# A streaming encoder layer on 8 cores: the order of the first tiles' work

### What is the reference?

```python
h = _rmsnorm(x, norm_g)
a, g_a, u, v, g_b, r_a, r_b = split(h @ w_in)            # widths 512 x 5, 1024 x 2
pa = (trailing mean of a over 2/4/8/16 frames - a), per group @ w_pool, * pool_scale
y_a = (silu(g_a) * pa) @ w_a
y_b = (silu(g_b) * u * (W_s @ layernorm(v) + b_s)) @ w_b
out = x + (sigmoid(r_a) * y_a + sigmoid(r_b) * y_b) @ w_o
y = _rmsnorm(out, final_g)       # also returned: last 15 rows of a, layernorm(v) of the sample
```

### What was edited?

- `norm_g` comes as one row of 4 KB and is spread over the partitions by TensorE (a product with ones) and copied by VectorE.
- The identity matrix and the 13 columns come in one transfer (`pack`). The bias row, the spatial weights and the halo rows `xh` go to SyncE's queue, behind x.
- The work on `invc` that needs the columns is done later, after the last normalisation, with fewer small writes ahead.
- The transposes of a block stand ahead of the `v` product of the block before it; `v` is normalised on VectorE in place of ScalarE; two gate products of the first tile (`eb0`, `eb1`) are put between the `v` products.
- The transposes that write out the sample's pooling state stand behind the third merge block of the first tile.

```diff
@@ -135,8 +135,7 @@
     cp_d = din("cp", [60, DP])
-    cols_d = din("vecs", [P, 13])
-    ident_d = din("ident", [P, P])
+    pack_d = din("pack", [P, P + 13])
     ng_d = din("norm_g", [1, D])
@@ -174,11 +173,12 @@
         B2 = sb("B2", [P, 4, P], F32)
-        identf = sb("identf", [P, P], F32)
+        pack = sb("packs", [P, P + 16], F32)
+        identf = pack[:, 0:P]
         identb = sb("identb", [P, P], BF16)
         ones = sb("ones", [P, P], F32)
-        cols = sb("cols", [P, 16], F32)
-        row0 = sb("row0", [1, DP], F32)
+        cols = pack[:, P:P + 16]
+        ibase = sb("ibase", [P, H], F32)
         invc = sb("invc", [P, 4, H], F32)
@@ -200,6 +200,8 @@
 
+        row0 = Wof[0:1, 3584:4096]
+        grow = mgf[0:1, 1024:2048]
         S = Sched(nc, st)
@@ -383,12 +385,16 @@
                                                     op0=ALU.mult, op1=ALU.mult), [kmv, krs], [knm])
-            S.add("act", lambda e: e.activation(out=t.n[:, s, :], in_=bank[:, :], func=AF.Identity,
-                                                scale=rstd, bias=nmr), [bk, krs, knm], [t.kn[s]])
+            if dve:
+                S.add("dve", lambda e: e.tensor_scalar(out=t.n[:, s, :], in0=bank[:, :], scalar1=rstd, scalar2=nmr,
+                                                       op0=ALU.mult, op1=ALU.add), [bk, krs, knm], [t.kn[s]])
+            else:
+                S.add("act", lambda e: e.activation(out=t.n[:, s, :], in_=bank[:, :], func=AF.Identity,
+                                                    scale=rstd, bias=nmr), [bk, krs, knm], [t.kn[s]])
             if t.sample:
...
                 S.add("act", lambda e: e.activation(out=n32, in_=bank[:, :], func=AF.Identity,
-                                                    scale=rstd, bias=nmr), [bk, krs, knm, "wo_x"], [kn32])
+                                                    scale=rstd, bias=nmr), [bk, krs, knm, "wo_x", t.kn[s]], [kn32])
                 t.n32.append((s, n32, kn32))
@@ -459,14 +465,23 @@
 
-        def gb_group(t, g):
-            bank, bk = win_group(t, C_GB + g * P)
+        def gb_mm(t, g):
+            return win_group(t, C_GB + g * P)
+
+        def gb_act(t, bank, bk):
             sg, ksg = next_tmp()
             S.add("act", lambda e: e.activation(out=sg[:, 0:t.T], in_=bank[:, 0:t.T], func=AF.Silu), [bk], [ksg])
+            return sg, ksg
+
+        def gb_u(t, g, sg, ksg):
             bank2, bk2 = win_group(t, C_U + g * P)
...
             return g, sg, ksg
+
+        def gb_group(t, g, early):
+            sg = early[(t, g)] if (t, g) in early else gb_act(t, *gb_mm(t, g))
+            return gb_u(t, g, *sg)
 
@@ -630,43 +645,48 @@
 
-        def invc_steps():
-            S.add("dve", lambda e: e.memset(invc[:, :, :], 0.0), [], ["invc"])
-            for g, w in enumerate(WINDOWS):
-                for i in range(w - 1):
-                    S.add("dve", lambda e, g=g, i=i, w=w: e.memset(invc[:, g, i:i + 1], 1.0 / (i + 1) - 1.0 / w),
-                          [], ["invc"])
+        def invc_base():
+            for i in range(H):
+                S.add("dve", lambda e, i=i: e.memset(ibase[:, i:i + 1], 1.0 / (i + 1)), [], [("ib", i)])
 
...
                 S.add("dve", lambda e, g=g, w=w: e.tensor_scalar(
+                    out=invc[:, g, :], in0=ibase[:, :], scalar1=-1.0 / w, scalar2=0.0, op0=ALU.add, op1=ALU.max),
+                    [("ib", i) for i in range(H)], [("invc", g)])
+            for g, w in enumerate(WINDOWS):
+                S.add("dve", lambda e, g=g, w=w: e.tensor_scalar(
                     out=invc[:, g, :], in0=invc[:, g, :], scalar1=first_col, scalar2=1.0 / w,
-                    op0=ALU.mult, op1=ALU.add), ["cols"], ["invc"])
+                    op0=ALU.mult, op1=ALU.add), ["cols", ("invc", g)], [("invc", g)])
 
...
         t0, t1 = tiles[0], tiles[1]
-        dma("act", g_row[:, :], ng_d.partition_broadcast(P), [], ["g_row"], "c")
+        dma("act", grow, ng_d[:, :], [], ["grow"] + kmg[4:8], "c")
         x0 = [load_x_sub(t0, 0)]
...
         load_win(C_V + 256)
-        dma("act", identf[:, :], ident_d[:, :], [], ["identf"], "c")
-        dma("act", row0[:, :], bs_d[:, :], [], ["row0"], "c")
-        dma("act", cols[:, 0:13], cols_d[:, :], [], ["cols"], "c")
+        dma("act", pack[:, 0:P + 13], pack_d[:, :], [], ["identf", "cols"], "c")
         S.add("dve", lambda e: e.memset(ones[:, :], 1.0), [], ["ones"])
...
         S.add("act", lambda e: e.activation(out=warm, in_=ones[:, 0:1], func=AF.Square), ["ones"], [kwarm])
+        for _ in range(4):
+            bankw, bkw = next_ps()
+            S.add("pe", lambda e, bankw=bankw: e.matmul(out=bankw[:, 0:P], lhsT=ones[:, :], rhs=ones[:, :], start=True,
+                                                        stop=True), ["ones"], [bkw])
+        invc_base()
         S.add("dve", lambda e: e.memset(WT32v[64:128, :, 0:64], 0.0), [], kW32)
         S.add("dve", lambda e: e.memset(WS32, 0.0), [], kS32)
-        load_spatial("act")
 
...
         kx["h"] = (Wof[:, 1024:2048], "wo_h")
+        dma("sp", kx["s1"][0], xs_d[P:2 * P, :], [], ["wo_x"], "c", "loadx")
+        dma("sp", row0, bs_d[:, :], [], ["row0"], "c")
+        load_spatial("sp")
+        load_spatial_s("sp")
         dma("sp", kx["h"][0][0:H, :], xh_d[:, :], [], ["wo_h"], "c", "loadxh")
-        dma("sp", kx["s1"][0], xs_d[P:2 * P, :], [], ["wo_x"], "c", "loadx")
-        load_spatial_s("sp")
         load_tails()
@@ -674,7 +694,7 @@
             order += [C_RA + i * 256, C_RB + i * 256, ("Wa", i), ("Wb", i)]
-        kwo = [["wo_x", "wo_h", ("wo_n", 0), ("wo_n", 1)], ["wo_g", "wo_b", "wo_c"] + [("cpt", i) for i in range(4)]]
+        kwo = [["wo_x", "wo_h", ("wo_n", 0), ("wo_n", 1)], ["wo_g", "wo_b", "wo_c", "row0"] + [("cpt", i) for i in range(4)]]
 
@@ -686,19 +706,23 @@
 
-        invc_steps()
-        make_invc()
-        S.add("dve", lambda e: e.tensor_copy(out=identb[:, :], in_=identf[:, :]), ["identf"], ["identb"])
-        spread_bs()
+        for h in range(2):
+            bankg, bkg = next_ps()
+            S.add("pe", lambda e, h=h, bankg=bankg: e.matmul(out=bankg[:, :], lhsT=ones[0:1, :],
+                                                             rhs=grow[:, h * 512:(h + 1) * 512],
+                                                             start=True, stop=True), ["grow", "ones"] + kmg[4:8],
+                  [bkg])
+            S.add("dve", lambda e, h=h, bankg=bankg: e.tensor_copy(out=g_row[:, h * 512:(h + 1) * 512],
+                                                                   in_=bankg[:, :]), [bkg], [("g_row", h)])
 
...
 
-        def start_scale(i):
+        def start_square(i):
             pk = prep_square(xk[i])
             load_weights(1)
-            return prep_scale(pk)
+            return pk
 
@@ -711,47 +735,47 @@
         def start_norm(i):
-            v_norm(*subs[i], *vb[i])
-
-        c = start_xpose(0, start_scale(0))
-        xi = start_scale(1)
-        c()
-        start_v(0, 0)
-        c = start_xpose(1, xi)
-        xi = start_scale(2)
-        c()
-        start_v(1, 0)
-        c = start_xpose(2, xi)
-        xi = start_scale(3)
-        c()
-        start_v(2, 0)
+            v_norm(*subs[i], *vb[i], True)
+
+        early = {}
+        pk = start_square(0)
+        S.add("act", lambda e: e.activation(out=identb[:, :], in_=identf, func=AF.Copy), ["identf"], ["identb"])
+        c = start_xpose(0, prep_scale(pk))
+        for i in range(1, 4):
+            xi = prep_scale(start_square(i))
+            c()
+            c = start_xpose(i, xi)
+            start_v(i - 1, 0)
         for i in range(3):
             start_v(i, 1)
-        c = start_xpose(3, xi)
-        xi = start_scale(4)
+        xi = prep_scale(start_square(4))
         c()
         start_norm(0)
+        c = start_xpose(4, xi)
         start_v(3)
-        c = start_xpose(4, xi)
-        xih = prep_scale(prep_square("h", H))
-        xi = start_scale(5)
+        xi = prep_scale(start_square(5))
         c()
         start_norm(1)
+        c = start_xpose(5, xi)
+        eb0 = gb_mm(t0, 0)
+        start_norm(2)
+        c()
+        start_v(4)
+        eb1 = gb_mm(t0, 1)
+        start_norm(3)
+        start_v(5)
         load_weights(1)
-        ch = transpose_pe(xih, hTh[:, :, :], "hTh", H)
-        start_v(4)
-        c = start_xpose(5, xi)
+        ch = transpose_pe(prep_scale(prep_square("h", H)), hTh[:, :, :], "hTh", H)
         ch()
-        c()
-        start_norm(2)
-        load_weights(1)
-        start_v(5)
-        start_norm(3)
-        load_weights(1)
+        early[(t0, 0)] = gb_act(t0, *eb0)
+        early[(t0, 1)] = gb_act(t0, *eb1)
+        start_norm(4)
+        start_norm(5)
+        load_weights(2)
+        spread_bs()
         setup_spatial()
         spread_tails()
-        start_norm(4)
-        start_norm(5)
+        make_invc()
         load_weights(len(order))
@@ -791,7 +815,7 @@
 
-        def stage_M(t, nxt, nx, mid=()):
```

(26 more changed lines are left out.)

### What did one profiled run look like?

How to read it: one execution, slowest core, us unless ns; L and a number is a source line. 1 busy time by engine, 2 the same in 40 slices (tenths; PEclk the granted TensorE clock), 3 DMA queues, 4 the chain that set the end, 5 groups by cost and what they waited for, 6 DMA issues and landing times.

```text
span 853.6 us, 13029 instructions; the slowest of 8 cores (849.1 to 853.6 us)
## 1 busy us (share of the span) xinstructions
PE 799.6 (94%) x4020; PEld 387.0 (45%) x4020; DVE 491.9 (58%) x813; ACT 275.0 (32%) x459; POOL 111.2 (13%) x277
## 2 busy tenths in 40 slices
PE   0669969999899999999999999999999999999996
PEld 0536534764444444444444444444444444444442
DVE  1336844565765585647655675557554765467445
ACT  1432322423242333324242424333332423242322
POOL 1246000213010200011010201020002101120001
PEclk9989989999999999999999999999999999999999
DMA  8959990166104050234114230505022501320202
GB/s 193 198 86 141 173 233 4 8 192 206 41 13 127 35 173 1 50 99 148 50 36 114 85 114 13 136 27 172 1 56 94 182 16 38 111 99 1 101 0 99
DMA packets 51235, 78.26 MB, mean 92 GB/s; under 512 B 33416, under 2 KB 33544, under 8 KB 50912
## 3 DMA queue, kind: packets, MB, share of 16 engines
q1 hardware_dynamic: 45822, 62.87, 23.9%
q0 software_dynamic: 4560, 13.76, 10.2%
q10 hardware_dynamic: 786, 0.80, 0.5%
HBM read 65.34 MB, written 18.50 MB: 98 GB/s over the span
## 4 chain that ended last, share of the span: by engine, by line
PE 78%; DVE 11%; issue 5%; ACT 2%; DMA 2%; POOL 1%; DVEq 0%; ACTq 0%; POOLq 0%
PE ps L351 61%; PE ps L524 14%; DVE tmp L432 6%; DMA cols<-vecs 2%; PE ps L372 2%; DVE pa L439 1%; PE ps L479 1%; DVE fa L457 1%; ACT junk L540 1%; DVE carry L450 1%; POOL stats L299 1%; DVE tmp L421 0%; DVE xr L536 0%; ACT hT L335 0%; PE ps L331 0%
## 5 line engine op out<-in xcount | busy, mean ns | idle before, releaser
L351 PE MATMUL ps<-hT,Win 128*128 128x512 bf16 (+1 forms) x2304 | 493.3, 368 | 1.0 <-ACT Wo L390 1.0
L351 PEld LDWEIGHTS ps<-hT,Win 128*128 128x128 bf16 x2304 | 224.3, 98 | 239.9 <-issue 3.2
L511 DVE TENSOR_TENSOR tmp<-ps,tmp 128x512 f32<-128x512 f32 (+1 forms) x72 | 47.6, 662 | 140.6 <-PE ps L351 135.7
L297 POOL TENSOR_SCALAR stats<-stats 128x1 f32<-128x1 f32 (+1 forms) x103 | 22.1, 214 | 703.0 <-ACT junk L307 372.5
L524 PE MATMUL ps<-Wo,mg 128*128 128x512 bf16 x512 | 111.8, 379 | 0.0
L503 ACT ACTIVATE tmp<-ps 128x512 f32<-128x512 f32 (+1 forms) x72 | 41.3, 573 | 146.5 <-PE ps L351 142.0
L524 PEld LDWEIGHTS ps<-Wo,mg 128*128 128x128 bf16 x512 | 50.1, 98 | 60.2
L536 DVE TENSOR_TENSOR xr<-ps,xr 128x512 f32<-128x512 f32 x68 | 46.8, 690 | 45.8 <-PE ps L524 41.4
L351 PE MATMUL ps<-fa,Wa 128*128 128x512 bf16 x256 | 65.7, 379 | 0.9 <-DVE fa L457 0.9
L351 PE MATMUL ps<-s_bf,Wb 128*128 128x512 bf16 x256 | 65.7, 379 | 0.0
L432 DVE TENSOR_TENSOR tmp<-tmp 128x512 f32<-128x512 f32 (+9 forms) x90 | 60.2, 669 | 9.4
(11 more groups left out here) (91 smaller groups left out, 498.8 us busy)
## 6 DMA issues: line engine op xcount, KB each, us to landing
xr<-xp SPq DMA_DIRECT2D x64, 512.0 KB, 8.1
yp<-xr SPq DMA_DIRECT2D x32, 512.0 KB, 2.7
Win<-w_in POOLq DMA_DIRECT2D x18, 512.0 KB, 13.7
Wo<-w_o POOLq DMA_DIRECT2D x2, 1024.0 KB, 28.7
xr<-xs SPq DMA_DIRECT2D x3, 512.0 KB, 9.3
Wa<-w_a POOLq DMA_DIRECT2D x4, 256.0 KB, 25.3
Wb<-w_b POOLq DMA_DIRECT2D x4, 256.0 KB, 26.1
ys<-xr SPq DMA_DIRECT2D x2, 512.0 KB, 3.2
```

What stands on the lines that cost most here:

```text
L351: ins = e.matmul(out=bank[:, 0:cols_n], lhsT=l, rhs=r, start=(i == 0), stop=(i == n - 1))
L511: S.add("dve", lambda e: e.tensor_tensor(out=sa[:, 0:T], in0=ya[:, 0:T], in1=sa[:, 0:T], op=ALU.mult), [kya, ksa], [ksa])
```

### How long did it take before?

| | |
|---|---|
| time, median of 3 runs (lowest to highest) | 855.53 us (854.79 to 855.79) |
| time of the profiled execution | 855.18 us |
| its span, slowest core | 853.6 us |
| spans of the 8 cores | 849.1 to 853.6 us |
| TensorE (PE) busy | 799.6 us, 94% |
| VectorE (DVE) busy | 491.9 us, 58% |
| ScalarE (ACT) busy | 275.0 us, 32% |
| GpSimd (POOL) busy | 111.2 us, 13% |
| chain that ended last | PE 78%, DVE 11%, issue 5%, ACT 2%, DMA 2% |
| PE busy in 0 to 20, 20 to 40, 40 to 60 us | 2.04, 12.62, 12.19 us |
| PE busy in 60 to 80, 80 to 100, 100 to 120 us | 18.96, 19.44, 12.23 us |

### What was expected?

The prediction took the kernel as bound by TensorE (94% busy), though waiting where the change acts. Start 17 us, state transposes 4 and gate products 1 to 2 summed to 22 us, so 834 us, range 826 to 845.

### What happened to the run time?

New time over old: 0.9832, so faster.

| | before | changed |
|---|---|---|
| time, median | 855.43 us | 841.15 us |
| ratio, 95% interval | | 0.9832 [0.9812, 0.9851] |
| span of the slowest core; of all cores | 853.6; 849.1 to 853.6 us | 839.0; 835.6 to 839.0 us |
| TensorE busy, share | 799.6 us, 94% | 803.9 us, 96% |
| VectorE, ScalarE busy | 491.9, 275.0 us | 496.7, 271.1 us |

The kernel is faster by 1.7%, about 14 us.

A forecast was written before the change was run, and what follows sets the result against it.

The forecast's parts named there:

- the sum: Whole kernel: start 17 us, state transposes 4 us, gate products 1 to 2 us; together 22 us, so 834 us.
- The start: First stage: first scaling at 11 us instead of 22.02, v ends near 39 us instead of 56.5; 17 us gained.
- All on the path: First stage: all 17 us by which v ends sooner shorten the kernel, since TensorE is nearly full afterwards.
- the way to the other side: After v: xh, bias row, spatial weights queued behind x land 25 us late, giving 859 us; chance of slower 0.04.
- Normalising on VectorE: counted as nothing: First stage: normalising v on VectorE costs VectorE time but frees ScalarE's queue; counted as nothing.
- the other two terms: After the start: moving the state transposes, 4 us, and pulling the gate matmuls ahead, 1 to 2 us.
- The state transposes: Merge stage: moving them removes VectorE's 5.74 us wait, but the last pooling group needs the same work; 4 us.
- The gate products: First stage: gate matmuls pulled ahead fill gaps, worth 1 to 2 us.

### Why was the prediction right, and where its sum was too large?

I forecast 834 us, between 826 and 845; measured were 841.15 us. Direction and range held, the gain was 14 us where the sum said 22.

**The main cause.** The gain is time in which TensorE no longer stands idle, nearly all of it at the start: it was busy for 77.5 of the first 120 us before and for 96.9 after, and over the span it stood for 853.6 - 799.6 = 54.0 us before and for 839.0 - 803.9 = 35.1 us after. Three parts of the change were measured. The constants alone (`norm_g` as one row, the identity and the columns in one transfer, the `invc` work on the columns later), put into the kernel before, took it to 851.5 us, a gain of 4.3 us; that kernel's own order cost it some, and no run shows how much. With the state transposes put back the changed kernel took 846.3 us: their move is worth 4.7 us. With the gate products put back it took 845.3 us: they are worth 4.0 us. Together these are 13.0 of 14.4 us. The interval of each gain reaches about 1.5 us to either side, so the three are not told apart in size. Not tried alone were the order of the transposes and the `v` products, and four products with ones that the change puts at the head of TensorE's list.

**The start: its times right, within three microseconds.** I said that the wait for the columns held the first scaling, that it would then follow its square near 11 us, that x would set the pace from there, its sixth block landing near 30 us, and that `v` would end near 39 us. The scaling starts at 8.52 us in place of 22.02, the sixth block lands at 4.18 + 24.6 = 28.8 us with ScalarE's square waiting for it, and `v` ends at 40.30 in place of 56.53 us: 16.2 us sooner, against 17 forecast.

**"All on the path": wrong, and the main error.** I counted all 17 us of the start as gained, since TensorE is nearly full afterwards. Taken alone the constants gave 4.3 us, and the two parts judged below (4.7 and 4.0 us) leave 5.7 of the 14.4 us for the start and all the rest. Of the 16.2 us by which `v` ended sooner, and with the gate products' work also gone from the next stage, only 68.51 - 58.23 = 10.3 us were left at the first spatial product. TensorE stands 6.60 us for the transposes of the halo rows `xh` and then runs at the lower clock, where the two set-up products (the spread bias row and the sums of the spatial weights) take 2.05 + 2.08 us; at the upper level they took 1.10 + 1.13. The late `xh` is the way to the other side that I had named, `xh` queued behind all of x, at a small size: it was issued at 9.81 us in place of 3.81 and landed at 42.97, 2.7 us after `v` had ended. But it is not all: with `xh` fetched early alone the kernel took 840.0 us, not clear of the change, and the first spatial product came no sooner (median of the eight cores 56.83 us, against 56.86).

**"Normalising on VectorE: counted as nothing": wrong where `xh` comes early.** It holds VectorE's list while GpSimd works out the root, 1.6 to 1.95 us in each block, with `xh` behind it, so that the transposes of an early `xh` began only 1 us sooner. With the normalisation back on ScalarE as well the kernel took 836.1 us, 5.4 us better than the change by the ratios, and a gain of 19.8 us against the 22 of the sum. Less than half of what this brought to the first stage is the ends of the two waits: the transposes of `xh` began 1.6 us sooner than in the changed kernel. The rest is a step that my sum did not have, the clock: TensorE's wait before them was 0.6 us or less on six of the eight cores in place of 5.8 to 6.6, and from the transposes to the first spatial product it took 7.90 us in place of 10.67 (medians). Two cores that began these transposes at the same moment, 46.20 us, show it alone: that of the changed kernel, where the clock had fallen, reached the first spatial product at 57.14 us, that of the kernel with only the normalisation put back, at the upper clock, at 54.09 us. ScalarE's queue does get free, as I said: with the normalisation on ScalarE `v` ended 3.8 us later at the median. But that was not what came last.

**Why the time still fell in the range.** The start brought about 11 us less than I counted, the other two terms together about 3 us more, and the range was wide enough for the difference. That it held is in part luck.

**The state transposes: right.** I counted 4 us of the 5.74 us wait, since the last pooling group still needs the same VectorE work. Measured 4.7 us; 2.04 us of the wait are left, at that group's product. A part of the 4.7 us is the clock, which my count did not have: behind the old wait 16 gate products took 5.17 us, later ones 3.62.

**The gate products: undersized.** I counted 1 to 2 us, as fillers of gaps. They are worth 4.0 us: without them the wait before the transposes of `xh` is 10.82 us in place of 6.60. The wait that cost the start its gain is the one that they filled.

### What carries over to other kernels?

When a late start is cured, what it hid is next: list all that the engine meets in order between the cured wait and the dense part, with the time at which each would be ready, and do so for small transfers at the end of a queue too. Before an operation is moved to an engine that also makes its input, look at what comes back from a third engine in between: an engine that works in order stands there, and the next block's work stands behind it. A wait of TensorE can cost more than its length, so look also at the durations and the granted clock of the rows behind it. If taking away one wait gives little, look in that run's timeline both for a second wait behind it and for the clock, and compare all cores, before the theory is dropped.

### What did the runs show of the hardware that was not expected?

A 64 KB transfer of 16 rows took 33.2 us from issue to landing as the twelfth in SyncE's queue, and 8.0 us as the third in ScalarE's queue in the run that fetched it early; the mean rate of all transfers over the first 125 us was 171 GB/s in both. Of the 33.2 us, SyncE's issuing instruction alone took 7.77; in the kernel before it took 0.65. A wait of 6.60 us cost more than its length: the clock was at 0.50 from 45 to 50 us and 0.56 from 50 to 55 us, though TensorE was busy throughout the second. On two cores that began the same products at 46.20 us, the next stage was reached at 57.14 us where the clock had fallen and at 54.09 us where it had not. The Trainium skill has the idle level as half of the busy one (TensorE: Matmul & The Clock Gate, "What's actually happening"); the trace agrees: granted clock 0.50 against 1.00, and set-up products of 2.05 us against 1.10 us.
